# One transformer layer in fp32 on eight cores: the input norm's division taken out of the activations and put behind the projections

## The chip, the cores and the metric

The kernel runs on the eight cores of one Trainium2 chip. All cores run the same program on different tokens and exchange nothing. A core has TensorE (PE: matmuls, with PEld for its weight loads), VectorE (DVE), ScalarE (ACT), GpSimd (POOL) and SyncE (SP), and 16 DMA engines. The metric is the device time in microseconds of the slowest core. The kernel before takes 419.45 us (median of 3 runs, 419.29 to 421.22).

## What is computed

One layer with three mixers (gated linear attention or GLA, an mLSTM, an RG-LRU), a gated sum of their outputs, and a feed-forward network with a short convolution. D_MODEL is 1024; the prompt has 512 tokens and every core has four tokens of a sample of its own with their states. What the change touches is the beginning:

```python
xn = rmsnorm(x, p['norm_mix_g'])                       # x / sqrt(mean(x^2) + eps) * g
proj = (xn @ p['w_in'] + p['b_in']).astype(f32)
gq, gk, gv, gg, ga, mu, mi, mf, mo, rx, ry, gates = jnp.split(proj, _offsets(IN_SIZES), axis=-1)
...
lg = (jax.nn.log_sigmoid(ga @ p['w_gla_a2'] + p['b_gla_a2']) / GLA_TAU)
o, gS_new = gla_chunked(q, k, v, lg, gS)
mcv, mconv_new = causal_dwconv(mu, mconv, ...)         # the mLSTM's short convolution
xc, rconv_new = causal_dwconv(rx, rconv, ...)          # the RG-LRU's
```

Every core's time axis has T = 516 columns: 512 for the prompt's tokens up to the end of the core's own 64 (columns ahead of the prompt's first token are zero and masked by `valid`), and 4 for its sample. The last 70 columns (`own`) are its own tokens with a halo of 2, and the sample.

## The kernel before

**Two parts.** Matmuls run on operands rounded to fp32r. Each operand x is split into a rounded part xh and a rest xl, and a product takes three matmuls: xh wh, xl wh, xh wl. For the input these are `xnh` and `xnl`; for the weights `whi` and `wlo`. (Some gate and feed-forward weights are used whole, in plain fp32.)

**Weights.** All weights come as 139 units of 128 x 1024 (512 KB), in the order in which TensorE wants them, into a ring of slots in SBUF. SyncE issues the transfers in order (L482); it waits until the unit that had the slot has been read (`unit_read`). A unit that is the first in its slot waits for nothing, or, for slots in space that is free only later, for the event that frees it. ScalarE rounds each unit (L866, one of HS = 5 places of `whi`), and VectorE or GpSimd (`lo_engine`) subtracts to leave the low part in the slot (`split_lo`, L441). Ahead of TensorE these two steps run through; the ring has SLOTS = 7 slots, three more from the gates on and three more from `out` on (`EXTRA`).

**Order.** `JOBS` lists the products: `small` (the GLA's rank-16 gate and the two mLSTM gates, unit 0), `k0`, `k1` (units 1, 2), `q` (3, 4), `v0` to `v4` (5 to 8, v0 to v3 for the prefix's four groups of tokens, v4 for the own ones), `mu0` to `mu3` (9 to 12), `rx0` to `rx3` (13 to 16), `gg` (17 to 20), `ry` (21 to 24), `mo` (25 to 28), six `gate` (29 to 52), then `br`, `out`, `up`, `down`. `small`, `k`, `mu` and `rx` have channels on the partitions and all 516 columns in two banks of 258; the others have tokens on the partitions. Job n writes the banks of job n - 2, so TensorE waits until that one is evacuated (`job_done`). `STEPS` puts the mixers' work between the jobs: for each engine `follow` emits, job by job, the roundings of units due there (`rounded_at`), the job's part, and the steps behind it. So every engine's order is written out by hand, and a step that waits holds back all that is behind it on its engine.

**Start.** x comes in four quarters on SyncE's queue, then par, unit 0, the constants (`con`, `valid`, `wa2`) between units 1 and 2, and on GpSimd's queue the mixer's transfers, behind x. ScalarE and VectorE square x and add pairs of blocks (L873, L1193, L1195), TensorE sums them over partitions with a tile of ones (L542) into two banks, ScalarE takes the root (L876) and VectorE the reciprocal (L1199). VectorE multiplies each of the eight blocks of x by g and 1/std (L1202), ScalarE rounds it (L882), and VectorE or GpSimd (blocks 2, 4, 6) makes the rest (`left`, L448). Then `small` runs, block by block as these come. Behind `k0` stands a2 (L603, L604), the product of the rank-16 gate, which ScalarE's `glog` (L912 on) takes through a log-sigmoid; VectorE's `glog` and `mrows` scan it and the mLSTM's gates and end with a series for the RG-LRU's lambda (L1310 to L1320). ScalarE's `glog` stands behind the rounding of unit 9 in its program, and VectorE's evacuations of v2, v3 and v4 stand around `mrows`.

**Evacuation.** The bias is added where a product leaves PSUM: `masked` (L1210) for k, mu and rx, (product + bias) x valid, a scalar_tensor_tensor with the bias per partition; L1225 for v, with `bv` broadcast.

## Time and profile before

| | |
|---|---|
| median, lowest, highest | 419.45, 419.29, 421.22 us |
| profiled execution | 419.7 us |
| its span, slowest core | 417.9 us |
| spans of all cores | 411.5 to 417.9 us |
| granted TensorE clock, mean by core | 0.944 to 0.969 |
| PE, PEld busy | 356.7, 240.7 us |
| DVE, ACT, POOL busy | 268.6, 225.5, 188.7 us |
| matmuls | 1796 |
| DMA | 81.14 MB, 194 GB/s over the span |
| transfers of raw | 139 of 512 KB, 5.9 us to landing (median) |

The span is the time from the first to the last instruction of the slowest core; the profiled execution's own time holds a little around it. A line L515 is the helper that records nearly every matmul of the projections, so its rows are told apart by tiles and time. The chain of waits is the sequence of work that ended last, followed backwards from the last instruction to what released each step. "Issue to landing" is the time from a DMA's issue until its semaphore says that all has arrived.

### The profile page before, as it was taken

How to read it: one execution, taken by the hardware profiler on the slowest of the kernel's cores; microseconds unless marked ns; L12 is line 12 of the kernel's file. 1: busy time of each engine (PE TensorE's matmuls, PEld its weight loads, DVE VectorE, ACT ScalarE, POOL GpSimd, SP SyncE). 2: the span in 40 equal slices, each digit the busy share in tenths (PEclk: the TensorE clock that was granted, in tenths of full speed). 3: DMA queues.
4: the chain of work that ended last, by engine and by line, in shares of the span. 5: the costliest groups of instructions: out<-in, count | busy, mean ns of one | idle time of the engine just before them, and what ended most of it. 6: DMA issues, size and time to landing. Idle time of an engine off the chain costs nothing.

```text
span 417.9 us, 5061 instructions; the slowest of 8 cores (411.5 to 417.9 us)
## 1 busy us (share of the span) xinstructions
PE 356.7 (85%) x1796; PEld 240.7 (58%) x1796; DVE 268.6 (64%) x445; ACT 225.5 (54%) x356; POOL 188.7 (45%) x106
## 2 busy tenths in 40 slices
PE   5859999949999999978999959487998878777972
PEld 4648987648999997743554236244454444344541
DVE  2694237971358734578948988555577676789841
ACT  2336384311445424529689447374695767756931
POOL 0559440170225122520720279658665665735590
PEclk9989999959999999999999969998899999999997
DMA  7992230320222115694876999999799999978301
GB/s 193 314 293 85 96 107 2 111 89 2 58 94 102 51 52 140 189 291 165 268 240 204 287 383 260 336 325 329 218 297 328 300 285 280 283 225 332 118 0 35
DMA packets 22832, 81.14 MB, mean 194 GB/s; under 512 B 2888, under 2 KB 3160, under 8 KB 22738
## 3 DMA queue, kind: packets, MB, share of 16 engines
q1 hardware_dynamic: 21344, 76.32, 58.0%
q0 software_dynamic: 880, 3.69, 3.2%
q10 hardware_dynamic: 584, 0.82, 0.5%
q8 instruction: 14, 0.23, 0.2%
q14 instruction: 10, 0.08, 0.1%
HBM read 79.63 MB, written 1.19 MB: 193 GB/s over the span
## 4 chain that ended last, share of the span: by engine, by line
PE 39%; DVE 19%; ACT 15%; DMA 13%; issue 9%; POOL 3%; SPq 1%; DVEq 0%; ACTq 0%
PE ps L515 30%; DMA raw<-w 10%; ACT whi L866 8%; DVE wlo L441 4%; ACT ps L1093 3%; DMA xr<-x 3%; POOL wlo L441 2%; DVE xr L1202 2%; PE ps L715 1%; DVE xg L1608 1%; PE ps L645 1%; PE ps L699 1%; PE ps L529 1%; PE ps L701 1%; PE ps L748 1%
## 5 line engine op out<-in xcount | busy, mean ns | idle before, releaser
L441 POOL TENSOR_TENSOR wlo<-raw,whi 128x1024 fp32r<-128x1024 f32 x66 | 171.7, 2614 | 190.1 <-ACT whi L866 190.0
L866 ACT ACTIVATE whi<-raw 128x1024 fp32r<-128x1024 f32 x112 | 114.5, 1052 | 56.3 <-DMA raw<-w 29.3
L441 DVE TENSOR_TENSOR wlo<-raw,whi 128x1024 fp32r<-128x1024 f32 x46 | 85.5, 1872 | 26.5 <-ACT whi L866 24.4
L515 PE MATMUL ps<-xnh,whi 128*128 128x258 f32 x176 | 38.6, 302 | 12.2 <-DVEq L1227 6.3
L515 PEld LDWEIGHTS ps<-xnh,whi 128*128 128x128 f32 x176 | 28.9, 200 | 14.1 <-DVEq L1227 6.7
L515 PE MATMUL ps<-xnl,whi 128*128 128x258 f32 x176 | 36.9, 292 | 0.0
L515 PE MATMUL ps<-xnh,wlo 128*128 128x258 f32 x176 | 36.9, 292 | 0.0
L515 PE MATMUL ps<-whi,xnh 128*70 128x512 f32 (+3 forms) x88 | 34.2, 388 | 2.3 <-POOL wlo L441 1.2
L515 PE MATMUL ps<-wlo,xnh 128*70 128x512 f32 (+3 forms) x88 | 33.7, 383 | 0.0
L515 PE MATMUL ps<-whi,xnl 128*70 128x512 f32 (+3 forms) x88 | 33.7, 383 | 0.0
L515 PE MATMUL ps<-whi,xn2h 128*70 128x512 f32 x66 | 30.5, 463 | 0.9 <-DVE xn2l L1579 0.9
L1375 DVE SCALAR_TENSOR_TENSOR ps<-frow,par,ps 128x70 f32<-128x70 f32 x88 | 19.6, 290 | 14.6 <-ACT ps L1093 14.2
L515 PEld LDWEIGHTS ps<-xnl,whi 128*128 128x128 f32 x176 | 28.9, 201 | 0.0
L515 PEld LDWEIGHTS ps<-xnh,wlo 128*128 128x128 f32 x176 | 28.7, 199 | 0.0
L515 PE MATMUL ps<-raw,xno 128*70 128x512 f32 x64 | 28.0, 593 | 0.0
L515 PE MATMUL ps<-wlo,xn2h 128*70 128x512 f32 x66 | 26.2, 397 | 0.0
L515 PE MATMUL ps<-whi,xn2l 128*70 128x512 f32 x66 | 26.2, 396 | 0.0
L515 PE MATMUL ps<-whi,hidh 128*70 128x512 f32 x44 | 18.1, 411 | 5.7 <-POOL wlo L441 4.1
L515 PE MATMUL ps<-raw,xn 128*70 128x512 f32 x44 | 21.7, 618 | 0.0
L515 PEld LDWEIGHTS ps<-whi,xnh 128*70 128x70 f32 (+2 forms) x88 | 13.4, 152 | 9.6 <-POOL wlo L441 1.7
L515 PEld LDWEIGHTS ps<-raw,xno 128*70 128x70 f32 x64 | 8.9, 142 | 16.7 <-issue 16.7
L515 PE MATMUL ps<-whi,hidl 128*70 128x512 f32 x44 | 17.3, 393 | 0.0
(349 smaller groups left out, 624.7 us busy)
## 6 DMA issues: line engine op xcount, KB each, us to landing
raw<-w SPq DMA_DIRECT2D x139, 512.0 KB, 5.9
xr<-x SPq DMA_DIRECT2D x4, 516.0 KB, 8.3
gates<-bgate POOLq DMA_DIRECT2D x1, 840.0 KB, 10.8
wm<-wm POOLq DMA_DIRECT2D x1, 768.0 KB, 13.0
o_C<-cno ACTq DMA_DIRECT2D x1, 516.0 KB
bd<-bd POOLq DMA_DIRECT2D x1, 512.0 KB, 15.3
...
```

Source lines behind the costliest of these rows:

```text
L441: eng.tensor_tensor(wlo[SLOT[u]], raw[SLOT[u]], whi[:, PLACE[u] % HS].bitcast(F32), ALU.subtract)\
L515: ins = mm(*args, **flags)
L529: return nc.tensor.transpose(out, in_, ident[0:k, 0:k])
L645: ins = mm(bank(7)[:, j * 256:(j + 1) * 256], kt[0:n, g, j * P:(j + 1) * P], vt[0:n, g, j * 256:(j + 1) * 256], start=g == 0, stop=g == NG ...
L699: mm(bank(b)[0:n, h * P:(h + 1) * P], mcv[:, h, a:a + n], wm[:, 1, h, :], start=True, stop=True)
L701: ins = mm(bank(b + 1)[0:n, h * P:(h + 1) * P], mrow[:, h, CW - 1 + a:CW - 1 + a + n], wm[:, 2, h, :], start=True, stop=True)
L715: ins = mm(bank(4 + h // 2)[:, (h % 2) * (P + 1):(h % 2 + 1) * (P + 1)], kw[0:n, g, h, :], vm[0:n, g, h, :], start=g == 0, stop=g == NG - 1)
L748: mm(bank(6 + w)[:, 0:SEQ], bd[:, w, i, :], xc[:, i, 0:SEQ], start=True, stop=True)
L866: func(whi[:, j % HS], raw[SLOT[u]], ACT.Copy).then_inc(s("hi"), 1)
L1093: ins = func(conv_bank(c)[:, j, :], frow[:, f, 0:CONVF], ACT.Identity, scale=par_("fcw", f), bias=par_("fcb", f))
L1202: v.scalar_tensor_tensor(out=xr[:, k, :], in0=xr[:, k, :], scalar=par_("g1", k), in1=rstd[:], op0=ALU.mult, op1=ALU.mult).then_inc(s("xn"), 1)
L1375: return v.scalar_tensor_tensor(out=out, in0=row[:, cols], scalar=w, in1=b, op0=ALU.mult, op1=ALU.add)
```

## The change

- x is no longer scaled by 1/std. ScalarE makes `xnh` straight from x and g (L902 after), VectorE makes `xnl` in one step, x g - xnh (L1225 after). The mean square comes behind `small` on TensorE (`ms`), in banks 4 and 5, and 1/std times `valid` is `rv`, in the space of the seventh ring slot.
- Since W (x g) / std + b is wanted, the products of small, k, mu and rx are multiplied by `rv` when they leave PSUM (`scaled`). For k, mu and rx the bias must then stand in the bank as b x std: two more matmuls per job (L593 after) of a `bias` tile with rows of ten diagonal blocks, and `sm`, std in rounded and low parts. The bias tile is made on the chip: TensorE transposes ten columns of par (`brow`), VectorE multiplies by a diagonal (`bdiag`), ScalarE rounds it twice, VectorE makes the low part.
- For products with tokens on the partitions, five tiny matmuls turn `rv` into columns `rcol` (`rcols`), which are the scale of the copies of q, v, gg, ry, mo and the gates.
- The biases of `small` are added later (`bif`, and in `ga`), with one more step in `mrows`.
- The ring has SLOTS = 6; the seventh slot opens ahead of `gg`, when rx is evacuated (`rx_ev` at 4). GpSimd no longer makes `xnl`; VectorE makes the low parts of units 0 and 1.
- SyncE issues par and unit 0 ahead of x; GpSimd issues the mixer's transfers behind the first job.

```diff
-SLOTS = 7
-EXTRA = ((("br", 0), 3, ("gate", 4)), (("out", 0), 3, ("br", 0)))
+SLOTS = 6
+EXTRA = ((("gg", 0), 1, ("gg", 0), "rx_ev", 4), (("br", 0), 3, ("gate", 4), "cno", 1), (("out", 0), 3, ("br", 0), "o2", 1))
+OPENS = [None] * SLOTS + [e for e in EXTRA for _ in range(e[1])]
...
+    "small0": [("brow", 0), ("ms", 0)], "k0": [("rcol", 0), ("a2", 0)], ...
...
+        rv_at = top[0] + 4 * UB * P * SLOTS
+        rv = at("rv", [P, T], rv_at)
+        sm = at("sm", [B_ROWS, T], rv_at + LINE, F32R)
...   # SyncE
+                elif OPENS[SLOT[u]] is not None:
+                    opened, count = OPENS[SLOT[u]][3:]
+                    sp_.wait_ge(s(opened), count)
...   # TensorE
-            keep_warm(8)
-            (mean square)
-            keep_warm(20)
+            keep_warm(24)
+            def brow(_):
+                pe.wait_ge(s("par_in"), 16)
+                pe.wait_ge(s("consts_in"), 48)
+                tr(bank(7)[0:NB, 0:P], par_("bk", 0, NB), P).then_inc(s("first_mm"), 1)
...
+                    if not plain_end:
+                        if i == 0:
+                            pe.wait_ge(s("bias"), 5)
+                        c = P * BIASED.index((what, i))
+                        for r, dst in enumerate((big, other)):
+                            ins = mm(dst[:, 0:HT], bias[:, c:c + P], sm[:, r * HT:(r + 1) * HT], start=False, stop=True)
...   # ScalarE
+            split(first[0:1])
+            for k in range(KD):
+                func(xnh[:, k, :], xr[:, k, :], ACT.Copy, scale=par_("g1", k)).then_inc(s("xnh"), 1)
+                if k % 2:
+                    func(xsq[:, k - 1, :], xr[:, k - 1, :], ACT.Square).then_inc(s("sq"), 1)
+            split(first[1:3])
+            for row in (0, 32):
+                ins = func(bias[row:row + NB, :], bdiag[:].rearrange("b n p -> b (n p)"), ACT.Copy)
+            (std, sm)
+            split(first[3:])
...   # VectorE
+            v.tensor_tensor(bias[64:64 + NB, :], bdiag[:].rearrange("b n p -> b (n p)"), bias[0:NB, :].bitcast(F32), ALU.subtract)
+            for r in range(2):
+                then(v.reciprocal(rv[:, half], std[:, half]))
+                ins = v.tensor_tensor(rv[:, half], rv[:, half], valid[:, half], ALU.mult)
+            def scaled(out, src, cols, at=0, rows=P):
+                return v.tensor_tensor(out, src, rv[at:at + rows, cols], ALU.mult)
+                if what == "small":
+                    (six scaled, bif)
+                    v.tensor_tensor(sm[32:64], std[32:64], sm[32:64].bitcast(F32), ALU.subtract).then_inc(s("bias"), 1)
...   # VectorE, mrows
-                v.scalar_tensor_tensor(out=rf[:], in0=rf[:], scalar=0.0, in1=rsp[:], op0=ALU.min, op1=ALU.subtract)
-                then(v.tensor_tensor(ri[:], ri[:], valid[0:H], ALU.mult))
+                v.tensor_scalar(rf[:], rf[:], bf_, 0.0, ALU.add, ALU.min)
+                then(v.scalar_tensor_tensor(out=ri[:], in0=ri[:], scalar=bi_, in1=valid[0:H], op0=ALU.add, op1=ALU.mult))
+                then(v.tensor_tensor(rf[:], rf[:], rsp[:], ALU.subtract))
...   # GpSimd
-            pool.wait_ge(s("x_in3"), 16)
+            pool.wait_ge(s("job"), 1)
             pool.dma_start(bv[:], io["bv"].partition_broadcast(P)).then_inc(s("mixer_in"), 16)
```

What this moves in the engines' programs, at three places.

TensorE from `small` to `k1`. Before, `k0` (unit 1) follows `small` (unit 0) directly; behind k0's last matmuls (wlo_174 is unit 1's low part, wa_56 is wa2) stand the four of a2 and then k1:

```order
L515 MATMUL ps<-xnh,wlo_174 128x258 x2
L603 MATMUL ps<-ga,wa_56 128x446 [waits s_consts_in,s_small_ev]
L604 MATMUL ps<-ga,wa_56 128x70
L603 MATMUL ps<-ga,wa_56 128x446
L604 MATMUL ps<-ga,wa_56 128x70
L515 MATMUL ps<-xnh,whi 128x258 [waits s_lo_pool,s_evac0]
L515 MATMUL ps<-xnh,whi 128x258
L515 MATMUL ps<-xnl,whi 128x258 x2
```

After, the transposition of the biases and the mean square stand between `small` (whose low part is wlo_179) and `k0`:

```order
L518 MATMUL ps<-xnl,whi 128x258 x2
L518 MATMUL ps<-xnh,wlo_179 128x258 x2
L532 MATMUL ps<-con,par 10x128
L553 MATMUL ps<-xsq,warm 128x258 x8
L518 MATMUL ps<-xnh,whi 128x258 x2
L518 MATMUL ps<-xnl,whi 128x258 x2
```

and behind `k0` (wlo_180) the bias matmuls and the five columns of 1/std come ahead of a2:

```order
L518 MATMUL ps<-xnh,wlo_180 128x258 x2
L593 MATMUL ps<-sm,bias 128x258 [waits s_bias]
L593 MATMUL ps<-sm,bias 128x258
L561 MATMUL ps<-warm,rv 128x1 [waits s_rstd]
L561 MATMUL ps<-warm,rv 128x1 x2
L561 MATMUL ps<-warm,rv 62x1
L561 MATMUL ps<-warm,rv 70x1
L628 MATMUL ps<-ga,wa_56 128x446 [waits s_consts_in,s_small_ev]
L629 MATMUL ps<-ga,wa_56 128x70
L628 MATMUL ps<-ga,wa_56 128x446
L629 MATMUL ps<-ga,wa_56 128x70
L518 MATMUL ps<-xnh,whi 128x258 [waits s_lo_pool,s_evac0]
```

So TensorE has new waits ahead of a2, for the constants in front of `k0`, and for `bias` and `rstd` behind it, while the mean square moved from the front of `small` to its end.

SyncE's transfers of the units 15 to 21, one per row, before (raw0 to raw6 are the slots):

```order
L482 DMA raw1_161<-w 128x1024 [waits s_unit_read]
L482 DMA raw2_162<-w 128x1024 [waits s_unit_read]
L482 DMA raw3_163<-w 128x1024 [waits s_unit_read]
L482 DMA raw4_164<-w 128x1024 [waits s_unit_read]
L482 DMA raw5_165<-w 128x1024 [waits s_unit_read]
L482 DMA raw6_166<-w 128x1024 [waits s_unit_read]
L482 DMA raw0_160<-w 128x1024 [waits s_unit_read]
```

and the same units after:

```order
L485 DMA raw3_169<-w 128x1024 [waits s_unit_read]
L485 DMA raw4_170<-w 128x1024 [waits s_unit_read]
L485 DMA raw6_172<-w 128x1024 [waits s_rx_ev]
L485 DMA raw5_171<-w 128x1024 [waits s_unit_read]
L485 DMA raw0_166<-w 128x1024 [waits s_unit_read]
L485 DMA raw1_167<-w 128x1024 [waits s_unit_read]
L485 DMA raw2_168<-w 128x1024 [waits s_unit_read]
```

The transfer of unit 17, into raw6, now waits for the last evacuation of rx, and those behind it stand behind that wait, though their own slots are free earlier.

ScalarE around the end of rx, where `vm` are copies of the mLSTM's values and `whi` roundings of units, before:

```order
L866 ACTIVATE whi<-raw_165 128x1024 [waits s_unit_read,s_ring5]
L999 ACTIVATE vm<-ps 128x4x128 [waits s_gU_mm,s_mtok_mm]
L999 ACTIVATE vm<-ps 128x4x128 [waits s_mtok_mm]
L866 ACTIVATE whi<-raw_166 128x1024 [waits s_unit_read,s_ring6]
L999 ACTIVATE vm<-ps 128x4x128 [waits s_mtok_mm]
L999 ACTIVATE vm<-ps 62x4x128 [waits s_mtok_mm]
L866 ACTIVATE whi<-raw_160 128x1024 [waits s_unit_read,s_ring0]
```

and after:

```order
L1020 ACTIVATE arg<-arg,ccol 70x70 x3
L1028 ACTIVATE vm<-ps 128x4x128 [waits s_gU_mm,s_mtok_mm]
L1028 ACTIVATE vm<-ps 128x4x128 [waits s_mtok_mm] x2
L1028 ACTIVATE vm<-ps 62x4x128 [waits s_mtok_mm]
L891 ACTIVATE whi<-raw_172 128x1024 [waits s_unit_read,s_ring6]
L891 ACTIVATE whi<-raw_171 128x1024 [waits s_unit_read,s_ring5]
L891 ACTIVATE whi<-raw_166 128x1024 [waits s_unit_read,s_ring0]
L891 ACTIVATE whi<-raw_167 128x1024 [waits s_unit_read,s_ring1]
```

Before, units 19 and 20 (raw_165, raw_166) are rounded between the copies, and 17 and 18 ahead of them; after, all four (raw_172, raw_171, raw_166, raw_167) stand behind the last copy.

## Rows read from the trace of the kernel before

**Rows 1.** Page, its first line: the span.

```profile
span 417.9 us, 5061 instructions; the slowest of 8 cores (411.5 to 417.9 us)
```

**Rows 2.** Busy time by stretch, all engines; columns in the first row.

```profile
core 7: us, PE busy (x) PEld busy (x) DVE busy (x) ACT busy (x) POOL busy (x), PEclk, DMA share, GB/s
89.70:95.80 6.10, 6.10 (x28) 6.10 (x29) 1.66 (x8) 1.06 (x1) 2.37 (x1) 0.50 0.27 86
120.00:150.00 30.00, 30.00 (x256) 29.91 (x255) 21.38 (x39) 12.99 (x21) 8.29 (x7) 1.00 0.22 71
150.00:183.00 33.00, 32.28 (x208) 25.15 (x208) 16.03 (x23) 12.45 (x17) 10.06 (x5) 1.00 0.59 166
230.00:280.00 50.00, 39.18 (x138) 20.04 (x137) 38.55 (x41) 27.39 (x30) 31.23 (x17) 0.90 1.00 318
```

**Rows 3.** Chain of waits, 2 to 90 us: start us, us, what.

```profile
2.13 11.47 DMA xr<-x
...
33.52 7.46 PE ps L515 x60
...
43.07 6.09 PE ps L515 x49
...
49.17 4.08 DMA raw<-w
...
53.27 1.06 ACT whi L866
...
89.70 8.71 PE ps L515 x48
```

**Rows 4.** Chain of waits, 159 to 242 us.

```profile
159.05 5.70 PE ps L515 x24
...
230.63 11.02 DMA raw<-w
```

**Rows 5.** Timeline, 7 to 51 us: start us, us, engine, instructions [idle before <-releaser].

```profile
7.07 0.62 SPq L476 DMA_DIRECT2D wa<-wa  x1
...
15.11 1.14 PE L542 MATMUL ps<-xsq,warm 128*128 128x258 f32 x4 [0.92 <-DVE xsq L1195]
...
16.87 3.39 DVE L1199 RECIPROCAL rstd<-rstd 128x258 f32<-128x258 f32 x2 [1.81 <-ACT rstd L876]
...
24.49 0.80 PE L515 MATMUL ps<-xnh,whi 128*128 128x258 f32 x2 [3.77 <-DVE xnl L448]
...
39.57 2.04 DVE L441 TENSOR_TENSOR wlo<-raw,whi 128x1024 fp32r<-128x1024 f32 x1 [5.55 <-ACT whi L866]
...
41.53 0.87 DVE L1210 SCALAR_TENSOR_TENSOR kf<-ps,par,valid 128x258 f32<-128x258 f32 x2
...
50.33 1.23 DVE L441 TENSOR_TENSOR wlo<-raw,whi 128x1024 fp32r<-128x1024 f32 x1 [0.39 <-ACT whi L866]
```

**Rows 6.** DMA issues, the constants' last: size, us from issue to landing.

```profile
wa<-wa SPq DMA_DIRECT2D x1, 16.0 KB, 14.1
```

**Rows 7.** DMA issues of raw, four stretches: 50:55, 77:78, 155:160, 160:165.

```profile
raw<-w SPq DMA_DIRECT2D x2, 512.0 KB, 5.7
...
raw<-w SPq DMA_DIRECT2D x1, 512.0 KB, 3.5
...
raw<-w SPq DMA_DIRECT2D x1, 512.0 KB, 4.7
...
raw<-w SPq DMA_DIRECT2D x3, 512.0 KB, 6.6
```

**Rows 8.** Timeline, 156 to 165 us: rx's last copy; a low part on GpSimd.

```profile
156.20 0.21 DVE L1239 TENSOR_SCALAR rrow<-ps,par 128x4 f32<-128x4 f32 x1
...
162.07 2.41 POOL L441 TENSOR_TENSOR wlo<-raw,whi 128x1024 fp32r<-128x1024 f32 x1 [8.40 <-ACT whi L866]
```

**Rows 9.** Timeline of TensorE, 89 to 96 us: pairs of matmuls of mu0.

```profile
89.70 0.80 PE L515 MATMUL ps<-xnh,whi 128*128 128x258 f32 x2 [6.33 <-DVEq L1227]
...
95.83 0.41 PE L515 MATMUL ps<-xnh,wlo 128*128 128x258 f32 x2
```

239 lines of the change are left out of this document (134 added, 105 removed).

## The prediction

> **What bounds the kernel now.** I read the span and the slices first, then busy time by stage, then the chain of waits, then the places where the chain leaves TensorE. The span is 417.9 us on the slowest core, and the profiled execution took 419.7 us as a whole, so 1.8 us lie around the span [rows 1]. It stands 0.25 us above the median of 419.45. Three stretches matter.
>
> The first is the start. The last quarter of x lands at 13.60 us [rows 3], then the norm is made, and the first projection, `small`, has its last block's matmuls from 33.52 us, and 60 matmuls follow each other. But the chain does not stay on TensorE: at 49.17 us it goes to the transfer of weight unit 9, which is rounded on ScalarE at 53.27 us, and ScalarE's program puts the logarithms of the GLA gate behind that rounding [rows 3]. From that instruction the chain runs through the gate's scan, `mrows` and the lambda series on VectorE, and ends when the copy of `v3` out of its PSUM bank frees the bank: TensorE stood for 6.33 us before the first matmul of `mu0` at 89.70 us [rows 3, 9]. So what the start is worth is read at the rounding of unit 9, not at `small`.
>
> The second is `mu0` to `mo`. TensorE is busy 30.00 of 30 us and 32.28 of 33 us there, with little DMA [rows 2]. An added matmul costs its full time, and so does a late weight unit. `gg` runs without a wait from 159.05 us, and the matmuls of the mLSTM state follow at 164.75 us [rows 4].
>
> The third is everything behind the state `cno`: the chain goes to the transfer of raw at 230.63 us and the DMA engines are busy all the time from 230 to 280 us at 318 GB/s [rows 2, 4]. The slots that this stage fills open with `cno`, so a delay before it moves the whole rest. I see no slack between the end of `gg` and `cno`: mC, ry, mnum, mo, the RG-LRU gates and mst follow each other by the same waits in both kernels.
>
> **The start.** x now comes behind par and one weight unit, 714.5 KB, some 2.3 us at 318 GB/s [rows 2], so at about 16 us. `small` needs only x, its weights and g1, and is done near 19 us instead of 34 us. That is the size of what the change moves. What follows is a new row of waits ahead of `k0`'s end:
> - TensorE meets the transposition of the biases, which waits for all three constants. The last, wa2, was issued at 7.07 us and took 14.1 us [rows 5, 6]; the bytes ahead of it are the same now, so 21.2 us.
> - The mean square: four pairs at 1.14 us [rows 5], with the transposition done at 26.1 us. Beside it VectorE makes the diagonal tile of 1280 columns, 1.25 times the 1.23 us of a 1024-column one [rows 5], and ScalarE its two copies, 1.25 times 1.06 us [rows 3], done at 26.2 us.
> - VectorE: the low part of the biases 1.5 us, two reciprocals 3.39 us, two products with `valid` and six of `small`, at half of 0.87 us each [rows 5], 3.5 us, the copies 0.3 us, and the low part of std, 516 columns, 0.8 us. 26.2 + 9.5 = 35.7 us.
> - TensorE waits for that with the bias matmul of `k0`, whose weights' matmuls were done at 32 us. Then 0.25 us for two bias matmuls, 0.6 us for five columns, 2.1 us for a2 (from 33.52 + 7.46 to 43.07 us before [rows 3]), and `k1` with its bias, 6.0 us. q starts at 44.7 us at the best; before it was 48.87 us, just ahead of the issue of unit 9 at 49.17 us [rows 3].
>
> TensorE idles over 3 us ahead of the bias matmul. After 3.77 us of idling a pair of matmuls took 0.80 us, and after 6.33 us of it 0.80 us too, with 0.41 us only from 95.83 us on [rows 5, 9]; between them the granted clock was 0.50 of full speed [rows 2], 1.2 GHz instead of 2.4. From 89.70 to 95.83 us, work worth 3.5 us took 6.1 us, so up to 2.6 us go there. Some of VectorE's new steps have two SBUF inputs and run while GpSimd rounds units 2 to 4: a 1024-column one took 2.04 us beside GpSimd and 1.23 us alone [rows 5], 0.8 us on the chain. The Trainium skill ("GPSIMD Engine Reference", Key points) says that GpSimd shares its SBUF interfaces with VectorE and that instructions of VectorE with two SBUF inputs contend; by that rule the 0.8 us are to be counted, without it q starts that much earlier, and the two durations side with it. So q starts between 44.7 and 48.1 us; I take 47.0, with most of the clock's loss.
>
> The ring has six slots until `gg`. Unit 9 takes the slot of unit 3, no longer that of unit 2: its transfer is issued when q is half through, 1.4 us behind q's start. It lands 4.08 us later if alone [rows 3], 5.7 us as one of two close together [rows 7]; now unit 8 goes just ahead of it, and I take 5.0 us. 47.0 + 1.4 + 5.0 + 1.06 = 54.5 us, against 54.33 us. `mrows` has one more step of 516 columns, at most 0.87 us, taken as 0.4. So `mu0` starts 0.6 us later than before, within -2.7 (44.7 us and 4.08 us) and +2.9 us (48.1, 5.7 and 0.87 us). The 15 us won at `small` are gone by then: k0's tail, the unit's slot and the gate's chain eat them.
>
> The mixer's transfers on GpSimd's queue, issued behind x before, now go out behind `small`, near 19 us; `v0`, whose evacuation needs them, is done after 50 us. No cost. The evacuations change from an add and a mask to a product, of the same length. Gate, q, gg, ry and mo take a scale with their copy: nothing.
>
> **mu and rx.** Eight jobs get two bias matmuls each, 258 columns. `small` to `k1` ran at 0.12 us per matmul of this kind (7.46 us for 60 [rows 3]): 16 x 0.12 = 1.9 us, all on the path [rows 2]. As plain fp32, at 1.14 us for four [rows 5], it would be 4.6 us; they are rounded, so I take 1.9.
>
> **gg.** Before, its four units were in the ring long ahead, rounded during rx. Now unit 17 goes into the seventh slot, which holds 1/std until the last evacuation of rx, at 156.20 + 0.21 us by the old clock [rows 8]. SyncE waits for it, and units 18 to 22, whose slots are free, stand behind it in its queue. So at 156.6 us six transfers start, 2.4 us before TensorE wants the first. The first lands 4.7 us later [rows 7], the next every 0.524 MB / 318 GB/s = 1.65 us [rows 2]: 161.3, 163.0, 164.6, 166.3 us. ScalarE takes 1.06 us for each, then VectorE 1.23 us for 17 and 19 and GpSimd 2.41 us for 18 and 20 [rows 3, 5, 8]. Ready at 163.6, 166.5, 166.9 and 169.8 us; a unit's six matmuls take 5.70 / 4 = 1.4 us [rows 4]. `gg` ends at 171.2 us instead of 164.75: 6.4 us late, and with low clock behind an idle stretch of 4.6 us, 7.0 us. Bounds: 3.5 us for the first [rows 7] and all at full clock, with 1.4 us spacing, gives 4.3 us; spacing as for the three issued from 160 to 165 us, which took 6.6 us in the median behind one of 4.7 us [rows 7] (some 2.4 us apart), gives 9.8 us. The skill ("HBM Reference", Specifications (TRN2)) gives about 358 GB/s for a core of a pair; by that the spacing is 1.46 us and `gg` ends 0.6 us earlier, while the rows with seven other cores at the same place show slower landings.
>
> **Sum.** 0.6 + 1.9 + 7.0 = 9.5 us later than 419.7 us, 429.2 us, and 428.9 us against the median.
>
> **Rivals.**
> A. The gain of the start reaches the end and gg's wait is hidden. The chain would have to follow q's start, 44.7 against 48.87 us, and unit 17 would have to be there: -4.2 + 0.4 + 1.9, 417.6 us, or 414 us if the matmuls of bias hide in waits and `mrows` too. For it: 15 us less before `small`. Against it: the chain passes through unit 9's transfer [rows 3], and a lone unit needs 3.5 + 1.06 + 1.23 us [rows 7, 3, 5] where 2.4 us are left. This is the other side; it decides from the point where unit 17 is ready by 159 us and `mu0` starts below 86 us.
> B. Both waits at their good bounds: -2.7 + 1.9 + 4.3 = 3.5 us, 423 us. For it: the DMA engines are 22% busy from 120 to 150 us [rows 2], so the burst starts on an idle queue.
> C. Both at their bad ones: +2.9 + 1.9 + 9.8 = 14.6 us, 434 us. For it: all cores send the burst at about the same time, and GpSimd's chain of 2.41 us steps follows each late landing.
> D. The change does not do what it says at the start: x lands no earlier for `small`, or the constants come so late that q starts at 51 us or later. Then the front costs 5 us instead of 0.6, 433 us.
>
> **Chances.** Forecast 0.52, B 0.20, C 0.10, D 0.06, A 0.12. A spreads over 414 to 419 us, so 0.07 of it is faster by over 0.5% (2.1 us, which is about what a measurement of this kernel tells from no change) and 0.05 is not; of B 0.04 falls within 0.5%. Faster 0.07, within 0.09, slower 0.84. The likeliest case has 425 to 433 us for itself; with B and most of C and D the range is 421 to 433.5 us.
>
> **What would show it.** Right: matmuls of `small` done before 20 us; the bias matmul of `k0` waiting for VectorE to some 36 us; q from 47 us; unit 9 rounded no earlier than 53 us; the first matmul of `mu0` between 88 and 92 us after a wait of some 6 us for VectorE; then a wait of 4 to 5 us for VectorE's low part ahead of `gg`, shorter ones for GpSimd's within it, and ScalarE waiting for raw there; everything from mC on later by one amount. Wrong: `mu0` before 86 us, or `gg` without a wait. Then rival A holds.

## The result and the profile after the change

Timed in turn with the kernel before on one chip, the changed kernel took 435.4 to 436.9 us where the kernel before had a median of 419.84 us: the ratio is 1.0388, with a 95% interval of 1.0347 to 1.0429, so about 16.3 us more. (The median over all its timed runs is 443.48 us; two of them show a lower clock on one die, and such runs are left out of every ratio here, for either kernel.) Forecast were 9.5 us more, 428.9 us in a range of 421 to 433.5. The direction was right, the size was not. The profiled execution took 436.77 us; its slowest core is core 4, where before it was core 7, and the spans of the cores now lie between 426.3 and 435.0 us.

```profile
span 435.0 us, 5117 instructions; the slowest of 8 cores (426.3 to 435.0 us)
```

Since the slowest core changes from run to run, I compare means over the eight cores of a profiled execution. Each number is the start of a TensorE instruction in the timelines of all cores: the first matmul of q, the first of `mu0`, the last matmul of rx3 with weights (its two bias matmuls come behind it), the first of `gg`, the first of `mst`.

| us, mean of 8 cores | q | mu0 | rx ends | gg | mst |
|---|---|---|---|---|---|
| before | 48.5 | 88.7 | 153.3 | 157.3 | 221.4 |
| changed | 52.7 | 96.7 | 163.0 | 171.5 | 237.7 |
| later by | 4.2 | 8.0 | 9.7 | 14.2 | 16.3 |

So the loss arises at three places. It is 8.0 us at `mu0` (forecast 0.6), 1.7 us in mu and rx (forecast 1.9; fourteen of the sixteen bias matmuls lie in this stretch), and 6.7 us from the end of rx to `mst` (forecast 7.0). Behind `mst` nothing is added: the mean of the spans is 15.6 us longer. The first place is where the forecast failed.

**The front.** The timeline of TensorE in the changed kernel (start, duration, engine, line, instructions, and in brackets the idle time before them with what ended it; L593 is a bias matmul, L561 are the matmuls of rcol, L628 those of a2):

```profile
19.05 0.50 PE L518 MATMUL ps<-xnh,whi 128*128 128x258 f32 x2 [0.95 <-DVE xnl L1225]
...
38.77 0.80 PE L593 MATMUL ps<-sm,bias 96*128 96x258 f32 x2 [8.32 <-DVE sm L1276]
39.50 2.05 PE L561 MATMUL ps<-warm,rv 1*128 1x1 f32 x10
41.41 1.83 PE L628 MATMUL ps<-ga,wa 16*128 16x446 f32 x2
...
45.42 0.80 PE L518 MATMUL ps<-xnh,whi 128*128 128x258 f32 x2
...
53.85 0.28 PE L518 MATMUL ps<-whi,xnh 128*70 128x256 f32 x1
...
98.36 0.80 PE L518 MATMUL ps<-xnh,whi 128*128 128x258 f32 x2 [5.58 <-DVEq L1287]
```

`small` is at its last two blocks at 19.05 us, where before that was 33.52 us [rows 3]. Then TensorE stands for 8.32 us ahead of the bias matmul of `k0`, and q starts at 53.85 us. What VectorE did in the idle stretch, with GpSimd's row beside it, and ScalarE's rounding of unit 9 further on:

```profile
27.49 1.48 DVE L1246 TENSOR_TENSOR bias<-bdiag,bias 10x1280 fp32r<-10x1280 f32 x1 [2.63 <-ACT bias L908]
29.00 1.77 DVE L1252 RECIPROCAL rv<-std 128x258 f32<-128x258 f32 x1
30.03 4.83 POOL L449 TENSOR_TENSOR wlo<-raw,whi 128x1024 fp32r<-128x1024 f32 x2 [0.99 <-ACT whi L891]
30.80 1.85 DVE L1253 TENSOR_TENSOR rv<-rv,valid 128x258 f32<-128x258 f32 x1
...
34.36 0.77 DVE L1253 TENSOR_TENSOR rv<-rv,valid 128x258 f32<-128x258 f32 x1
...
38.03 0.69 DVE L1276 TENSOR_TENSOR sm<-std,sm 32x516 fp32r<-32x516 f32 x1 [0.24 <-DVE bif L1271]
...
61.08 1.06 ACT L891 ACTIVATE whi<-raw 128x1024 fp32r<-128x1024 f32 x1 [1.51 <-DMA raw<-w]
```

The chain that was forecast to end at 35.7 us ends at 38.7. It begins 1.3 us later, and the two products with `valid` take 1.85 and 0.77 us, beside GpSimd's two passes of 4.83 us, where I had half of 0.87 each [rows 5]. The larger part shows in the busy time by stretch (granted clock after the last engine; 0.50 of full speed is 1.2 GHz, 1.00 is 2.4 GHz):

```profile
core 4: us, PE busy (x) PEld busy (x) DVE busy (x) ACT busy (x) POOL busy (x), PEclk, DMA share, GB/s
30.00:38.70 8.70, 0.45 (x4) 0.25 (x3) 8.20 (x13) 1.71 (x3) 4.83 (x2) 0.71 0.38 153
38.70:45.40 6.70, 6.63 (x20) 4.62 (x20) 2.27 (x7) 0.85 (x1) 0.00 (x0) 0.50 0.00 0
45.40:50.00 4.60, 4.60 (x22) 4.58 (x22) 0.00 (x0) 1.06 (x1) 2.36 (x1) 0.50 0.37 118
50.00:54.00 4.00, 4.00 (x33) 4.00 (x33) 0.00 (x0) 0.00 (x0) 0.00 (x0) 0.92 0.00 0
```

The clock is at its lower level from 38.7 us to past 50 us, through rcol, a2 and half of `k1`. Unit 9 is rounded at 61.08 us, where it was 53.27 us [rows 3], and `mu0` follows 37.3 us later, where that was 36.4.

**gg.** The chain of waits (start, duration, what), and then the timeline at `gg`:

```profile
55.56 5.50 DMA raw<-w
...
165.93 6.21 DMA raw<-w
```

```profile
172.16 1.06 ACT L891 ACTIVATE whi<-raw 128x1024 fp32r<-128x1024 f32 x1 [2.88 <-DMA raw<-w]
173.25 1.23 DVE L449 TENSOR_TENSOR wlo<-raw,whi 128x1024 fp32r<-128x1024 f32 x1 [3.87 <-ACT whi L891]
173.47 1.06 ACT L891 ACTIVATE whi<-raw 128x1024 fp32r<-128x1024 f32 x1 [0.25 <-DMA raw<-w]
...
174.63 0.67 PE L518 MATMUL ps<-whi,xnh 128*70 128x512 f32 x1 [5.97 <-DVE wlo L449]
```

As forecast, SyncE issues the burst right behind rx's last copy, and `gg` waits for the low part on VectorE. On this core, the slowest, the first transfer took 6.21 us (forecast 4.7), the next was there 1.3 us behind it (forecast 1.65), and TensorE waited 5.97 us. Over the eight cores the first transfer took 3.2 to 6.2 us, 4.5 as a mean, and the wait was 3.0 to 6.0 us, 4.2 as a mean.

### The profile page after: what moved, and what is told of

Same layout as the page of the kernel before. It is cut to its first block, busy times and chain, and to the rows that moved or that the text cites. A ratio compares the mean times of both kernels' runs of the same rounds, so it can differ in the third digit from the quotient of the medians.

```text
span 435.0 us, 5117 instructions; the slowest of 8 cores (426.3 to 435.0 us)
## 1 busy us (share of the span) xinstructions
PE 364.5 (84%) x1819; PEld 247.2 (57%) x1819; DVE 275.6 (63%) x460; ACT 227.6 (52%) x354; POOL 181.5 (42%) x101
## 4 chain that ended last, share of the span: by engine, by line
PE 39%; DVE 22%; ACT 16%; DMA 10%; issue 8%; POOL 4%; SPq 1%; DVEq 0%; ACTq 0%
PE ps L518 30%; ACT whi L891 8%; DMA raw<-w 7%; POOL wlo L449 4%; DVE wlo L449 4%; ACT ps L1122 3%; DMA xr<-x 2%; DVE acc L1447 1%; PE ps L740 1%; DVE xg L1680 1%; PE ps L532 1%; DVE rg_i L1534 1%; DVE rg_i L1535 1%; DVE xnl L1225 1%; ACT tq L1144 1%
## 5 line engine op out<-in xcount | busy, mean ns | idle before, releaser
L449 POOL TENSOR_TENSOR wlo<-raw,whi 128x1024 fp32r<-128x1024 f32 x64 | 167.6, 2632 | 212.7 <-ACT whi L891 212.6
L449 DVE TENSOR_TENSOR wlo<-raw,whi 128x1024 fp32r<-128x1024 f32 x48 | 89.5, 1877 | 30.3 <-ACT whi L891 28.3
L518 PE MATMUL ps<-xnh,whi 128*128 128x258 f32 x176 | 38.7, 303 | 10.3 <-DVEq L1287 5.6
L518 PE MATMUL ps<-whi,xnh 128*70 128x512 f32 (+3 forms) x88 | 36.6, 416 | 7.2 <-DVE wlo L449 6.2
L518 PE MATMUL ps<-wlo,xnh 128*70 128x512 f32 (+3 forms) x88 | 35.7, 405 | 0.0
L518 PE MATMUL ps<-whi,xnl 128*70 128x512 f32 (+3 forms) x88 | 35.3, 401 | 0.0
L518 PEld LDWEIGHTS ps<-whi,xnh 128*70 128x70 f32 (+2 forms) x88 | 14.2, 161 | 15.9 <-issue 8.3
L518 PEld LDWEIGHTS ps<-whi,xnl 128*70 128x70 f32 (+2 forms) x88 | 14.3, 163 | 7.3 <-issue 1.9
## 6 DMA issues: line engine op xcount, KB each, us to landing
bd<-bd POOLq DMA_DIRECT2D x1, 512.0 KB, 10.4
```

The lines of the kernel that those rows point to most:

```text
L449: eng.tensor_tensor(wlo[SLOT[u]], raw[SLOT[u]], whi[:, PLACE[u] % HS].bitcast(F32), ALU.subtract)\
L518: ins = mm(*args, **flags)
```

## The experiments

All times of a table are means over the eight cores, as above; a ratio is to the kernel before on the same chip, with its 95% interval. The columns are of the profiled executions, the ratio is of the timed ones.

| kernel | q | mu0 | rx ends | gg | mst | ratio |
|---|---|---|---|---|---|---|
| before | 48.5 | 88.7 | 153.3 | 157.3 | 221.4 | 1 |
| changed, first | 52.7 | 96.7 | 163.0 | 171.5 | 237.7 | 1.0388 (1.0347 to 1.0429) |
| changed, again | 52.6 | 96.6 | 162.8 | 171.3 | 237.7 | 1.0402 (1.0348 to 1.0457) |
| before, new ring alone | 49.1 | 91.5 | 156.2 | 164.5 | 230.9 | 1.0249 (1.0220 to 1.0277) |
| changed, 7 slots | 52.0 | 93.2 | 159.7 | 164.0 | 227.6 | 1.0127 (1.0064 to 1.0189) |
| changed, k1 first | 40.8 | 86.6 | 153.2 | 161.7 | 229.0 | 1.0231 (1.0192 to 1.0270) |
| 7 slots and k1 first | 40.9 | 86.6 | 153.2 | 157.4 | 221.0 | 0.9996 (0.9951 to 1.0041) |
| the same, sm early | 40.7 | 86.5 | 152.9 | 157.1 | 220.6 | 0.9974 (0.9943 to 1.0005) |
| the same, lz moved | 40.9 | 79.8 | 145.0 | 149.3 | 212.8 | 0.9776 (0.9743 to 0.9808) |
| before, lz moved | 49.5 | 83.6 | 147.1 | 151.1 | 214.9 | 0.9819 (0.9777 to 0.9861) |

**The ring.** Three kernels. The first gives the kernel before the new ring and nothing else of the change:

```
-SLOTS = 7
+SLOTS = 6
-EXTRA = ((("br", 0), 3, ("gate", 4)), (("out", 0), 3, ("br", 0)))
+EXTRA = ((("gg", 0), 1, ("gg", 0), "rx_ev", 4), (("br", 0), 3, ...
```

> The kernel before with the ring of the changed kernel alone: six slots, and a seventh that opens for gg's first block behind rx's last copies. Theory (the ring's cost is independent of the rest of the change): 427 to 429.5 us (+7.5 to +9.5, ratio about 1.020), all of it between the end of rx and the end of gg, which takes 15 to 16 us in place of 8.5. There is also one slot less over the first stages: unit 7 waits for the first block to be read; theory says at most 0.5 us for that. Rival (the six-slot ring costs at the front, where q, v and mu0 wait for transfers, and this is part of the front's loss in the changed kernel): mu0 starts over 2 us later than in the kernel before (89.7 us), and the time is 430 to 434.

Measured: 427.75 to 428.7 us, ratio 1.0249, which is 10.4 us more (9.2 to 11.6); at `mst` it is 9.5 us. The theory had 7.5 to 9.5 us, all of it between the end of rx and the end of `gg`, and was wrong in that: 2.7 us are lost before `mu0`, over five times the 0.5 us that it allowed, and 6.7 us behind rx. So the rival has a part too: the ring costs at both ends.

The second gives the changed kernel its seventh slot back. The tiles `rv` and `sm` move to the place of `qn` and its neighbours, whose first other use lies behind rx:

```
-SLOTS = 6
+SLOTS = 7
-        rv_at = top[0] + 4 * UB * P * SLOTS
-        rv = at("rv", [P, T], rv_at)
-        sm = at("sm", [B_ROWS, T], rv_at + LINE, F32R)
+        rv = at("rv", [P, T], qn_at)
+        sm = at("sm", [B_ROWS, T], qn_at + LINE, F32R)
```

> The changed kernel with seven ring slots from the start, as in the kernel before: the scaling row tile and its two-piece form move to space whose first other use lies behind rx, so no slot has to be given up. Nothing else is changed. Theory, from the run of the kernel before with the new ring alone (+9.5 us): 426 to 429 us (ratio about 1.017), with mu0 1.5 to 3 us earlier than in the changed kernel (mean over the cores 96.7), the gap between rx and gg back at about 4 us (mean of the first matmuls 8.5 before each other now) and gg to mst back at about 64 us. Rival 1 (the ring's front part is hidden here behind the idle stretch and the low clock, since unit 9 is late with q anyway): mu0 stays at 96 to 97.5, only the 6.6 us at gg come back, time 429 to 431. Rival 2 (the two losses overlap: a later front had made gg's wait no dearer): under 5 us back, above 431.

Measured: 423.7 to 425.5 us, ratio 1.0127. That is less than the 426 to 429 us of the theory. At `mst` it is 10.1 us earlier than the changed kernel: 3.5 us are back at `mu0` and 6.9 us between the end of rx and `mst`, and 0.3 us are lost in between. Both rivals fall.

The third keeps six slots but lets the seventh open for `ry`'s first block, so that `gg` has its blocks early:

```
-EXTRA = ((("gg", 0), 1, ("gg", 0), "rx_ev", 4), ...
+EXTRA = ((("ry", 0), 1, ("ry", 0), "rx_ev", 4), ...
```

> The changed kernel in which the seventh slot of the ring opens for ry's first block of weights in place of gg's first: gg's four blocks go into the six ordinary slots, as these are read, and none of them waits for rx's last copies. Theory (gg's stage is 8.6 us longer than before because SyncE waits for rx's last copies ahead of gg's first transfer, and six transfers then start in one burst): gg's first matmul follows rx without a wait of several us, the stage takes 7 to 9 us less, the time is 427 to 430 us (ratio about 1.021). Rival 1 (six slots are too few whichever block waits, so the wait is met one stage later, in ry): 433 to 436. Rival 2 (gg's wait was for the rounding on VectorE, not for the transfers): gg's first matmul still waits 4 us or more, about 434.

Measured: ratio 1.0537 (1.0485 to 1.0589), 439.4 to 442.0 us, slower than the changed kernel. `gg` does follow rx after 4.25 us as a mean, but rx's end to `mst` takes 80.3 us where the changed kernel needs 74.7. In the timeline of its slowest core stands, at `ry`:

```profile
191.57 0.67 PE L518 MATMUL ps<-whi,xnh 128*70 128x512 f32 x1 [12.27 <-DVE wlo L449]
```

The wait was passed on to `ry`, and it is dearer there, because VectorE is then held by sums of the RG-LRU's convolution (`acc`, 2.83 and 2.73 us in the chain) before it comes to the low part. The theory (427 to 430 us) was wrong. Rival 1 (433 to 436 us) was right in its kind and too low by 6 us.

**The front: order and clock.** In the next kernel `k1`'s matmuls run right behind `k0`'s, into the banks of the mean square, and the bias matmuls, rcol, q and a2 follow in that order:

```
-    "k0": [("rcol", 0), ("a2", 0)],
+    "k1": [("rcol", 0)], "q0": [("a2", 0)],
...
+                        if (what, i) == ("k", 0):
+                            return
+                        if (what, i) == ("k", 1):
+                            pe.wait_ge(s("bias"), 5)
+                            for r, dst in enumerate(job_banks(n - 1)):
+                                ins = mm(dst[:, 0:HT], bias[:, 0:P], sm[:, ...
```

> The changed kernel with TensorE's order changed at the front: k1's matmuls run right behind k0's (into banks 4 and 5, free once the mean square is read), the two bias matmuls of k0 and k1 and the ten of rcol follow behind them, then q, then a2. So the wait for VectorE's chain is filled with k1's 6 us. Theory (the front's loss is the idle stretch and the low clock behind it, both in front of q): q starts at 41 to 43 us in place of 53.85, mu0 starts 8 to 12 us earlier than 98.4, and the time is 425 to 429 us (ratio 1.012 to 1.022). Rival 1 (from q on, VectorE's and ScalarE's gate chain behind a2, which comes about 5 us behind q's start here, or the landing of the v blocks, sets mu0's start): q starts as said, but mu0 gains under 5 us, time 431 to 434. Rival 2 (nothing, the loss lies elsewhere): 435 to 437.

Measured: 426.5 to 428.9 us, ratio 1.0231. q starts 11.9 us and `mu0` 10.1 us earlier, so the front's loss lies ahead of q, as the theory says. At `mst` the kernel is 8.7 us earlier. With the seventh slot as well:

> Seven slots from the start, and k1's matmuls ahead of the bias matmuls with a2 behind q. Theory (two independent losses: 8 us at the front, 9.5 with the ring of which part lies at the front too): against the 427.3 us of k1 first alone the ring gives back 6.6 us at gg and at most 2.7 at the front: 418 to 421 us (ratio 0.998 to 1.006), gg's first matmul about 4 us behind rx. Rival (with q earlier, VectorE's gate and row chain sets mu0, and the seventh slot brings nothing there; the rest is 2 us of bias matmuls and products in mu and rx): mu0 at 86 to 87 as a mean, time 420 to 422. Under 417 would say that there is a gain in the change beside its losses.

Measured: 416.7 to 421.8 us, ratio 0.9996. The two losses add up: `mst` is at 221.0 us, before it was 221.4. The 1.9 us of bias matmuls in mu and rx are still paid, and `mu0`, 2.1 us earlier than before, makes up for them. Yet q starts 7.6 us earlier than in the kernel before, and `mu0` only 2.1 us. Two rows of its slowest core say where that goes:

```profile
38.60 0.51 PE L597 MATMUL ps<-sm,bias 96*128 96x258 f32 x2 [2.67 <-DVE sm L1285]
...
88.49 0.80 PE L519 MATMUL ps<-xnh,whi 128*128 128x258 f32 x2 [6.90 <-DVEq L1296]
```

TensorE still waits 6.9 us for VectorE ahead of `mu0`. How much of the front is the clock's? Matmuls of the ones tile on itself were put ahead of the wait, 64 in the first kernel and 34 in the second:

```
                         if i == 0:
+                            for _ in range(64 or 34):
+                                mm(bank(6)[:, 0:P], warm[:], warm[:], ...)
                             pe.wait_ge(s("bias"), 5)
```

> The changed kernel with 64 matmuls of the ones tile on itself, into a bank that nobody reads, ahead of k0's wait for its bias rows (about 0.12 us each at full clock, so about 8 us: the length of the idle stretch). Nothing else is changed. Theory (the front was lengthened mostly by TensorE coming out of 8.3 us of idleness at a granted clock of 0.50): the clock stays at its upper level over the ten small matmuls, a2 and k1, which then take about 0.7, 2.1 and 6.0 us in place of 2.0, 4.0 and 8.3; q starts at 48.5 to 50 us in place of 53.85, mu0 starts 4 to 5 us earlier than the 98.4 of the changed kernel, and the time is 431 to 433 us (about +12 on the kernel before, ratio 1.029). Rival 1 (what counts is when VectorE's chain ends and the transfers land, the clock does nothing for it): q starts earlier but mu0 does not, time 435 to 437. Rival 2 (small shapes are slow whatever the clock): rcol and a2 keep their 6 us and only k1 gains 2.3; time about 434.

> The changed kernel with 34 matmuls of the ones tile ahead of k0's wait for its bias rows. The 64 of the earlier run took 14.5 us (0.226 each), 6 us more than the wait; 34 take 7.7 us and end about 0.6 us ahead of it. Theory (clock): between k0's bias matmul and q 15.1 us go down to about 9.7, as on the core of the earlier run where the clock held (42.67 to 52.36); q at 47.5 to 49.5 as a mean over the cores in place of 52.7, mu0 3 to 4 us earlier, time 431.5 to 433.5 (ratio 1.028 to 1.033). On some cores the clock fell again over the small matmuls even with 64 ahead, so the mean may gain 1 to 2 us less. Rival (VectorE's gate chain or unit 9's landing sets mu0, not q): mu0 gains under 1.5 us, time 434.5 to 437.

Measured with 64: ratio 1.0486 (1.0433 to 1.0538), `mu0` at 98.2 us, later than in the changed kernel, since they took 14.45 us in place of the 8 expected, 0.226 us each. On core 4 the clock held:

```profile
42.67 0.48 PE L596 MATMUL ps<-sm,bias 96*128 96x258 f32 x2
43.08 1.23 PE L561 MATMUL ps<-warm,rv 1*128 1x1 f32 x10
44.18 0.99 PE L631 MATMUL ps<-ga,wa 16*128 16x446 f32 x2
...
52.36 0.28 PE L518 MATMUL ps<-whi,xnh 128*70 128x256 f32 x1
```

From the bias matmul to q it is 9.69 us, where the changed kernel has 53.85 - 38.77 = 15.08: the low clock costs 5.4 us there. Rival 2 falls too: rcol and a2 begin 1.10 us apart in place of 1.91. But on five of the eight cores the clock fell again. On core 5 TensorE was busy without a break (us, PE busy, granted clock):

```profile
core 5: us, PE busy (x), PEclk, DMA share, GB/s
...
42.00:46.00 4.00, 4.00 (x36) 1.00 0.00 0
46.00:50.00 4.00, 4.00 (x16) 0.65 0.05 9
50.00:54.00 4.00, 4.00 (x20) 0.50 0.35 126
```

With 34: q and `mu0` 2.5 us earlier than in the changed kernel, `mst` 2.7 us, ratio 1.0366 (1.0287 to 1.0445). So q sets `mu0` one to one, which was the question against the rival. The theory wanted 3 to 4 us; the rest of the 5.4 us was lost as the clock fell to 0.50 on all eight cores, at some time between 39 and 43 us. To see whether a2's 16 rows let it fall, ten more matmuls of the ones tile were set around and between a2's halves:

```
+                full(4)
                 for j in range(2):
+                    if j:
+                        full(3)
...
+                full(3)
```

> The changed kernel with 34 matmuls of the ones tile ahead of k0's wait for its bias rows, and ten more of 0.226 us each around and between the two halves of a2 (2.3 us in all, into small's bank, which is free by then). Theory (rcol's matmuls with one row and a2's with 16 are what lets the clock fall behind a busy stretch): on at least six of the eight cores the granted clock from 42 to 50 us is 0.9 to 1.0 in place of 0.61 to 0.86 with the 34 alone, and k1 takes 6.0 to 6.3 us; q starts within 0.7 us of the 50.2 (mean) without the ten, as the 2.3 us that they take come back in k1. Rival (the clock falls some time after any disturbance, such as the 0.76 us of idleness ahead of the bias matmul, full matmuls or not): the clock is as low as without them, and q starts 2 us later, at 52.

Measured: ratio 1.0472 (1.0380 to 1.0563), q at 53.9 us as a mean. From 42 to 50 us the clock held on two cores and was 0.50 to 0.57 on the other six; here are core 0, and then core 1, where a2 starts at 42.74 us:

```profile
core 0: us, PE busy (x), PEclk, DMA share, GB/s
42.00:50.00 8.00, 8.00 (x64) 1.00 0.21 66
...
core 1: us, PE busy (x), PEclk, DMA share, GB/s
...
40.70:42.70 2.00, 2.00 (x9) 0.50 0.00 0
...
42.00:50.00 8.00, 8.00 (x25) 0.50 0.00 0
```

The bias matmul of core 1, for which TensorE was idle for 0.77 us:

```profile
39.03 0.50 PE L596 MATMUL ps<-sm,bias 96*128 96x258 f32 x2 [0.77 <-DVE sm L1284]
```

The theory falls as far as it blames a2: on core 1 the clock is down before a2 begins, and full matmuls do not hold it. The rival, a fall some time after any disturbance, had its 2 us and more. The idle 0.77 us ahead of the bias matmul stood there in this run and in the one with 34, but not in the one with 64, where the clock fell on five cores all the same; so the fall does not need them. rcol, ten matmuls with one row, stands in all three runs, and so do the bias matmul and a2. No run tried rcol by itself, so the cause stays open.

**The wait for the bias rows.** The low row of the deviation (`sm`) is formed ahead of the reciprocals instead of behind `small`'s evacuations:

```
+            dve.wait_ge(s("std"), 3)
+            v.tensor_tensor(sm[32:64], std[32:64], sm[32:64].bitcast(F32), ...
             for r in range(2):
                 half = slice(r * HT, (r + 1) * HT)
```

> The changed kernel with the low row of the deviation formed on VectorE ahead of the two reciprocals. k0's bias matmul then has its operands at about 30 us and runs right behind k0's matmuls. Theory (the wait only changes its name: rcol waits for the reciprocals until about 36, and a2 for small's evacuation and ga's bias on ScalarE until about 39.4): TensorE is idle for the same 8 us but for pieces, q starts 0.5 to 1.5 us earlier (k0's bias matmul of 0.8 and rcol's 2.0 us, at the low clock, are out of the way), time 0 to 1.5 us less. Rival (the wait for the bias rows is itself the loss): q 8 us earlier, time 429.

```profile
29.39 0.41 PE L593 MATMUL ps<-sm,bias 96*128 96x258 f32 x2
34.38 2.05 PE L561 MATMUL ps<-warm,rv 1*128 1x1 f32 x10 [4.58 <-DVEq L1257]
37.78 1.85 PE L628 MATMUL ps<-ga,wa 16*128 16x446 f32 x2 [1.36 <-ACT ga L922]
```

Measured: 430.8 to 434.5 us, ratio 1.0345 (1.0295 to 1.0396); q 2.9 us and `mu0` 3.0 us earlier than in the unchanged sibling of the same chip. The wait does change its name, to rcol's for the reciprocals (4.58 us) and a2's for ScalarE (1.36 us). Together they are 2.4 us shorter than the 8.32 us, which I had not expected: the theory allowed q 0.5 to 1.5 us, the rival 8, and neither is right. The rest of the gain, 0.5 us, is not taken apart. In the kernel with seven slots and k1 first the same edit brings little:

> As the run with seven slots and k1 first, with the low part of the deviation's row formed on VectorE ahead of the two reciprocals, in place of behind small's six scaled evacuations. Theory (the bias operands are then ready at about 30 us, and the next thing that is late is k0's scaled evacuation, for whose bank q waits, and rcol, both behind the reciprocals and small's evacuations): q starts 1 to 2.5 us earlier than without it (40.8 as a mean with k1 first alone), mu0 0 to 2 us earlier, time 0 to 2 us less than its sibling. Rival 1 (mu0 is set by VectorE's chain, whose start, the glog step behind a2, does not move by as much): no difference within 0.5 us. Rival 2 (0.7 us more ahead of the reciprocals is simply added): slower by up to 0.7.

Measured: 0.9974 (0.9943 to 1.0005) beside 0.9996, q 0.3 us earlier where the theory had 1 to 2.5. That is rival 1: no difference that the runs tell.

The unchanged sibling, run again for the comparison on one chip:

> The changed kernel unchanged, on one chip with the two that follow. Theory: ratio to the kernel before 1.035 to 1.043 as at first, mean over the cores of mu0's start 96 to 98. If it were under 1.030, the ring's share (the difference to 1.0127 with seven slots) would have been overstated by the chip.

Measured: 433.6 to 437.3 us, ratio 1.0402. The first comparison stands, and 1.0127 with seven slots lies far below it on either chip.

**From q to mu0.** ScalarE's rounding of unit 9 is put behind the gate's logarithms:

```
+                    if u == UNIT0["mu", 0] and u not in held:
+                        held.append(u)
+                        continue
...
                 func(rsp[:], rsp[:], ACT.Ln, bias=one[0:H]).then_inc(s("rlog"), 1)
+                split(held)
```

> The changed kernel with ScalarE's rounding of unit 9 (mu0's block) moved behind the gate's logarithms. Theory (VectorE's chain, which sets mu0's start, begins with these logarithms, and unit 9's landing and 1.06 us of rounding stand ahead of them: in the changed kernel ScalarE waits 0.5 to 1.5 us for the landing): mu0 starts 1.0 to 2.5 us earlier, time 1 to 2.5 us less (ratio about 1.034). Rival (unit 8's landing and q's copy hold the chain, not unit 9): no difference within 0.5 us.

Measured: ratio 1.0416 (1.0358 to 1.0475), `mu0` 0.6 us earlier where the theory had 1.0 to 2.5: no gain by time. On core 0 the logarithms begin 2.3 us earlier, at 57.76 us. The gain ends here, in VectorE's scan and GpSimd's low part of unit 9:

```profile
66.85 4.51 DVE L1342 TENSOR_TENSOR_SCAN bcum<-keep,zb 128x516 f32<-128x516 f32 x2
...
67.13 3.15 POOL L449 TENSOR_TENSOR wlo<-raw,whi 128x1024 fp32r<-128x1024 f32 x1 [7.43 <-ACT whi L894]
```

In the changed kernel the same two scans took less, on the same core:

```profile
69.10 2.36 DVE L1337 TENSOR_TENSOR_SCAN bcum<-keep,zb 128x516 f32<-128x516 f32 x2
```

GpSimd's pass, which stands ahead of the scans in the changed kernel, came to lie beside them here, and 2.15 of the 2.3 us were taken back. What else stands in VectorE's chain is the same in both kernels, the series for the decay constants `lz`. In the changed kernel (core 4), with GpSimd's row beside it:

```profile
89.03 0.17 DVE L1386 TENSOR_SCALAR lz<-lz 128x4 f32<-128x4 f32 x1
89.24 3.45 DVE L1388 SCALAR_TENSOR_TENSOR lz<-lz 128x4 f32<-128x4 f32 x7
...
90.31 6.95 POOL L449 TENSOR_TENSOR wlo<-raw,whi 128x1024 fp32r<-128x1024 f32 x3 [25.68 <-ACT whi L891]
...
92.72 2.27 DVE L1389 TENSOR_SCALAR lz<-par 128x4 f32<-128x4 f32 x1
...
95.09 2.19 DVE L1391 SCALAR_TENSOR_TENSOR lz<-lz 128x4 f32<-128x4 f32 x1
...
97.41 0.74 DVE L1284 SCALAR_TENSOR_TENSOR vt<-ps,rcol,bv 62x512 f32<-62x512 f32 x1
```

Nobody needs `lz` before the step behind `gate2`, but the copy of `v3` stands behind it. Moved behind `v4`'s copy and the columns (`mrowt`), in the best version so far and, as a control, in the kernel before:

```
+            def lam(_):
                 dve.wait_ge(s("lam_exp"), 1)
...
-    "v4": [("mrowt", 0)],
+    "v4": [("mrowt", 0), ("lam", 0)],
```

> Seven slots, k1 first, the deviation's low row early, and in addition VectorE's chain for the decay constants lz (in the kernel before 9.2 us at 78.3 to 87.5, between the mLSTM rows and the copy of v3) moved behind that copy, v4's, v5's and the columns', where VectorE waits for mu0 anyway. Theory: in every kernel so far mu0 starts right behind VectorE's copy of v3, for which TensorE waits 6 to 7 us, so VectorE's chain from v0 on sets mu0, whatever q does; without lz in it mu0 starts 5 to 7 us earlier (80 to 82 as a mean in place of 86.5), and the time is 411.5 to 414 us (ratio about 0.983). Rival (the blocks of mu's weights, or the matmuls of the turned keys, are next in line): mu0 gains under 3 us, time 415 to 418.

> The kernel before with the chain for the decay constants moved in the same way, as a control: does that gain belong to the change or to both kernels? Theory (both have the same wait): mu0 5 to 7 us earlier than 88.7, time 412.5 to 415.5 (ratio about 0.986). Between this and its sibling the difference then stays at 0 to 2 us in the sibling's favour, as it was 0.3 us without the move. Rival (in the kernel before, mu's second and third block arrive no earlier than now): under 3 us.

Measured: 409.6 to 410.5 us, ratio 0.9776 (0.9743 to 0.9808), which beats both kernels; and 410.4 to 413.7 us, ratio 0.9819 (0.9777 to 0.9861), for the control. `mu0` is 6.7 and 5.1 us earlier. In the chain of the best version nothing but TensorE is left ahead of `mu0` (core 0):

```profile
55.79 11.18 PE ps L519 x48
66.96 1.09 PE ps L533 x10
68.06 11.09 PE ps L519 x48
79.53 1.53 PE ps L651 x8
81.05 5.97 PE ps L519 x48
```

So most of this gain belongs to the kernel before as well. The best version's spans are 1.6 us shorter than the control's (mean over cores and timed runs, 404.8 against 406.5 us), with k1 first in it and the bias matmuls of mu and rx still paid; the intervals of the two ratios overlap, so whether the form of the change is worth anything by itself is not shown.

**mu and rx.** Seven slots, and the bias matmuls of mu and rx left out, so that mu and rx come out without their biases:

```
-                        for r, dst in enumerate((big, other)):
+                        for r, dst in enumerate((big, other)) if what == "k" else ():
```

> The changed kernel with seven slots from the start and without the sixteen bias matmuls of mu and rx (so mu and rx come out without their biases; k0 and k1 keep theirs). Theory: from mu0's start to rx's last matmul it takes 66.55 us as a mean with them and 64.6 in the kernel before, and the 16 matmuls of 258 columns are that difference: 1.7 to 2.0 us less, 64.6 to 64.9, and the time 422.5 to 423.5 (ratio 1.008). Rival (the difference is the copies with a two-tile product, 0.77 us a pair where the kernel before took 0.80, or the later copies of the weights): under 0.7 us back.

Measured: mu0 to the end of rx 64.85 us, where its sibling has 66.55 and the kernel before 64.6. Up to rx3's last matmul with weights these are fourteen matmuls, 1.7 us; with rx3's own two, up to the last matmul of all, it is 64.85 against 66.80 us, 1.95 us for the sixteen. That rests on the profiled executions (423.9 us with this kernel, 424.8 with its sibling); there is no ratio of times for it.

**The mixer's transfers.** In the version with seven slots, k1 first and sm early, they are issued behind x again:

```
-            pool.wait_ge(s("job"), 1)
+            pool.wait_ge(s("x_in3"), 16)
```

> Seven slots, k1 first, the deviation's low row early, with GpSimd's five transfers for the mixer issued as soon as x has landed, as in the kernel before, in place of behind small's last matmul. Theory (they are 1.2 MB that share the queues' engines with the first blocks of weights and the constants, but nothing late on the path waits for either): the same within 0.7 us as the sibling without it (418.7). Rival 1 (the earlier transfers delay con, valid and wa2 or the blocks u1 and u2, which small, k0 and the transposition wait for): slower by 1 to 3 us, seen in k0's start. Rival 2 (issued later they hold up GpSimd's rounding of u2 by 3 us, which k1 now waits for): faster by about 1 us.

Measured: 416.1 to 422.3 us, ratio 1.0009 (0.9962 to 1.0055), beside 0.9974 (0.9943 to 1.0005) of its sibling on another chip; q is at 40.9 us, the sibling's at 40.7. No difference that these runs tell. Rival 2 is out; rival 1 is not, since `mst` comes 1.5 us later than in the sibling (222.2 against 220.6 us) and the intervals of the ratios allow as much.

## Why the prediction was right or wrong

- **The start of q: wrong, and the cause of the miss.** The step that failed is the term of the front, 0.6 us at `mu0` in the sum, which measured 8.0 us; within it, it is q's start. Forecast was 47.0 us, it was 53.85. VectorE's chain was sized 3.0 us too short: 1.3 us for its later beginning and 1.75 us for two products beside GpSimd. As k0 was also done sooner than its 32 us, at 30.5, TensorE idled 8.3 us where the forecast has 3.7. From the bias matmul to q I had 9.0 us at full clock and 2.3 us of allowance, for the low one and for VectorE beside GpSimd; it took 15.1 us, 3.8 us over. At full clock it takes 9.7 us (core 4 with 64 matmuls), so 0.7 us are the sum's own and 5.4 us the clock's. I took the allowance from a stretch where mu0's large matmuls brought the clock back within 6.1 us [rows 2, 9]. Here it stayed down for over 11 us. The range for q, 44.7 to 48.1 us, was far too narrow for these two reasons. That the loss lies here is what k1 first shows, which fills the wait and brings 10.1 us back at `mu0`; why the clock stayed down so long is open.
- **Unit 9: right.** q + 1.4 us to its issue and 5.0 us to its landing were forecast; it was 1.7 and 5.5 us; from the rounding to `mu0` it took 0.9 us more than before, where `mrows` was to add 0.4. That a late q lands one to one on `mu0` is what the run with 34 matmuls shows (2.5 and 2.5 us).
- **The ring at the front: priced inside that term, not by itself.** The slot of unit 3 instead of unit 2 costs 2.7 us in the kernel before and 3.5 in the changed one. My sum had it as hidden behind an earlier q, since with q at 47.0 us unit 9 came out even.
- **"The 15 us won at `small` are gone by then": right**, and more than gone. `small` itself was done at 20.8 us on the slowest core, not before 20 us as the sign had it.
- **mu and rx: right.** 1.9 us forecast for sixteen matmuls, 1.95 measured by leaving them out.
- **gg: right in size.** 7.0 us forecast (bounds 4.3 and 9.8), 6.9 us back with the seventh slot. On the slowest core the first landing was 1.5 us dearer than taken and the following spacing smaller; over all cores the landing was 4.5 us (taken 4.7) and the wait 4.2 us (4.6).
- **Everything from mC on by one amount: right.** 16.3 us at `mst`, 15.6 us at the end of the profiled spans.
- **Rival D** (the start late, 433 us) named the right place with the wrong reason, late constants, and 5 us where it is 8. It got 0.06. The constants were in time: the transposition ran at 20.93 us, 21.2 forecast. Rival C's 434 us lies close to the measured time, but by luck: it has 2.9 us for the front and 9.8 for `gg`, where 8.0 and 6.7 were measured.
- **Steps not taken.** I read the wait of 6.33 us ahead of `mu0` [rows 9] and used it to place the chain, but did not ask what of VectorE's work in it could go; the largest gain over the kernel before lay there.
